# Four PSUM banks for the query tiles of the forgetting attention, and head means of seven query tiles as two f32r products

**Profile.** One profiled execution on the slowest core, in us unless ns is written; L12 is line 12 of the kernel. 1 busy time (PEld: TensorE's weight loads), 2 busy tenths in 40 slices (PEclk: granted clock), 3 DMA queues, 4 the chain that ended last, 5 costly groups with the idle time before them and its releaser, 6 DMA issues.

```text
span 2841.9 us, 33702 instructions
## 1 busy us (share of the span) xinstructions
PE 2816.2 (99%) x13582; PEld 2266.8 (80%) x13582; DVE 1285.6 (45%) x2025; ACT 1161.4 (41%) x1832; POOL 1110.6 (39%) x505
## 2 busy tenths in 40 slices
PE   9999999999999999999999999999999999999999
PEld 7888887777778888888888778888887677888887
DVE  5343353655554365334234445343337666443433
ACT  4233234565555534333235554333245565333323
POOL 4444443222235334444432224444443334444443
PEclk9999999999999999999999999999999999999999
DMA  4443242222223223333321113333222333332322
GB/s 162 154 141 122 94 151 68 80 78 80 81 78 120 81 74 98 99 99 105 102 77 52 59 39 104 97 97 121 92 86 88 110 114 98 97 97 97 115 93 82
DMA packets 83363, 275.54 MB, mean 97 GB/s; under 512 B 14183, under 2 KB 20583, under 8 KB 82568
## 3 DMA queue, kind: packets, MB, share of 16 engines
q1 hardware_dynamic: 73292, 257.10, 28.1%
q0 software_dynamic: 9440, 15.16, 1.5%
q10 hardware_dynamic: 476, 1.12, 0.1%
HBM read 271.13 MB, written 10.58 MB: 99 GB/s over the span
## 4 chain that ended last, share of the span: by engine, by line
PE 94%; DVE 3%; ACT 2%; DMA 1%; issue 0%; POOL 0%; SPq 0%; ACTq 0%; DVEq 0%
PE bank L452 19%; PE bank L454 19%; PE bank L453 19%; PE bank L684 8%; PE bank L688 8%; PE bank L686 8%; PE bank L711 2%; PE bank L943 2%; PE bank L752 1%; PE bank L738 1%; PE bank L1081 1%; PE bank L914 1%; PE bank L1124 1%; PE bank L973 1%; PE bank L1113 1%; PE bank L844 1%
## 5 line engine op out<-in xcount | busy, mean ns | idle before, releaser
L2504 POOL TENSOR_TENSOR w_lo<-raw,w_hi 128x1024 fp32r<-128x1024 f32 (+1 forms) x422 | 1073.4, 2546 | 1610.8 <-ACT w_hi L1229 1610.8
L1229 ACT ACTIVATE w_hi<-raw 128x1024 fp32r<-128x1024 f32 (+1 forms) x424 | 469.6, 1108 | 1238.5 <-PE bank L454 1045.8
L452 PE MATMUL bank<-a_hi,w_hi 128*128 128x512 f32 x1656 | 649.1, 392 | 0.0
L454 PE MATMUL bank<-a_lo,w_hi 128*128 128x512 f32 x1656 | 644.4, 389 | 0.0
L453 PE MATMUL bank<-a_hi,w_lo 128*128 128x512 f32 x1656 | 644.3, 389 | 0.0
L452 PEld LDWEIGHTS bank<-a_hi,w_hi 128*128 128x128 f32 x1656 | 310.9, 188 | 66.6 <-issue 2.4
L453 PEld LDWEIGHTS bank<-a_hi,w_lo 128*128 128x128 f32 x1656 | 311.0, 188 | 66.3 <-issue 2.4
L454 PEld LDWEIGHTS bank<-a_lo,w_hi 128*128 128x128 f32 x1656 | 310.9, 188 | 64.7
L684 PE MATMUL bank<-a_hi,w_hi 128*128 128x512 f32 x808 | 324.8, 402 | 3.0 <-DVE a_lo L1861 2.3
L688 PE MATMUL bank<-a_lo,w_hi 128*128 128x512 f32 x808 | 318.9, 395 | 0.0
L686 PE MATMUL bank<-a_hi,w_lo 128*128 128x512 f32 x808 | 317.5, 393 | 0.0
(11 more groups left out here) (334 smaller groups left out, 3446.3 us busy)
## 6 DMA issues: line engine op xcount, KB each, us to landing
raw<-in_w SPq DMA_DIRECT2D x360, 512.0 KB, 3.4
raw<-in_w SPq DMA_DIRECT2D x64, 704.0 KB, 4.1
bias_rows<-bias_table POOLq DMA_DIRECT2D x4, 2048.0 KB, 29.6
strip<-bias_rows SPq DMA_DIRECT2D x16, 448.0 KB, 4.1
cw<-in_cw POOLq DMA_DIRECT2D x4, 1024.0 KB, 6.3
terms<-forget_cumsum SPq DMA_DIRECT2D x8, 512.0 KB, 8.3
terms<-forget_cumsum SPq DMA_DIRECT2D x8, 384.0 KB, 6.6
x<-in_x_t SPq DMA_DIRECT2D x4, 512.0 KB, 8.1
```

The lines of the kernel that those rows point to most:

```text
L452: mm(dst, high[:, w], hi[:, kbase + b], start=start and b == 0, stop=False)
L454: last = mm(dst, high[:, w], lo[:, kbase + b], start=False, stop=stop and b == nk - 1)
L1229: act(w_hi[v % 3][:, 0:nk * P], raw[v % 5][:, 0:nk * P], ACT.Copy).then_inc(sem("w_hi_ready"), 1)
L2504: eng.tensor_tensor(w_lo[v % 5][:, 0:nk * P], raw[v % 5][:, 0:nk * P], w_hi[v % 3][:, 0:nk * P].bitcast(F32), ALU.subtract).then_inc(sem(" ...
```

**Old kernel.**

| what | value |
|---|---|
| time, median of three | 2843.3 us |
| the profiled execution | 2843.67 us, span 2841.9 us |
| TensorE busy | 2816.2 us (99%) |
| VectorE, ScalarE, GpSimd busy | 1285.6, 1161.4, 1110.6 us |
| granted clock of TensorE | 1.0 of full speed |
| f32r products of a unit, from start to start (timeline near 485 us) | 0.227 us |
| a subtraction from PSUM into f32r, 128x512 (L1822) | 0.68 us |
| TensorE's wait for a_lo at the gate's first product (L1070) | 0.7 us |

**Computes.**

```
y = xf * lax.rsqrt(jnp.mean(xf * xf, axis=-1, keepdims=True) + EPS)      # rmsnorm
...
q = rmsnorm(q.reshape(b, s, N_HEADS, HEAD_DIM), q_norm_g)                # block attention
...
kvf = hs @ shared_w_kvf                                                  # forgetting attention
k_sh = rms_norm(split_heads(kvf[..., :HD]), shared_k_norm_g)
f_logit = kvf[..., 2 * HD:].astype(jnp.float32) + shared_b_f.astype(jnp.float32)
f_cum = lax.cumsum(jax.nn.log_sigmoid(f_logit), axis=1).transpose(0, 2, 1)
q = rms_norm(split_heads(hn @ fox_w_q[j]), fox_q_norm_g[j])
```

**Modification.** Block attention, query tiles 5 to 11: ScalarE writes the square twice, in full into the bank of the mean and rounded to f32r into `square_hi`; VectorE subtracts (`square_low`); the head mean is two f32r products with an f32r copy of the constant matrix. ScalarE's root of the tile before now stands ahead of the squares and of the next weight rounding. Forgetting attention: query tiles use banks 0, 1, 2, 3, 0, 1, 2, 0; ScalarE's root of the tile before stands ahead of the square; the gate's product waits for `f_normed` 4 and chunk by chunk for `lo_done`; the mean of key tile 9 comes after 18 rather than 12 products of the first value tile. Two semaphores become one (left out below).

```diff
--- before.py
+++ after.py
...
@@ -157,6 +157,7 @@
         with ExitStack() as ph:
             raw_t = [sb(f"raw_t{i}", [P, S], F32, ph) for i in range(2)]
         p_hi = sb("p_hi", [P, 2, S], F32R)
+        square_hi, square_lo = p_lo[:, 0, :], p_lo[:, 1, :]
         vt = [sqtmp, sqsum]
         squares = [sqtmp, rstd]
         ple_squares = raw_t
@@ -202,6 +203,7 @@
                     wg_raw = sb("wg_raw", [P, NCH * 48], F32, ph3)
                     wg_hi = sb("wg_hi", [P, NCH * 48], F32R, ph3)
                     wg_lo = sb("wg_lo", [P, NCH * 48], F32R, ph3)
+                    mean_r = sb("mean_r", [P, P], F32R, ph3)
                 with ExitStack() as ph3:
                     prob = sb("prob", [P, 2, 10 * P], F32, ph3)
                     prob_t = sb("prob_t", [P, 5 * S], F32, ph3)
@@ -368,6 +370,7 @@
         z_at = [[0, 512, 1024, 896], [1536, 2048, 1280, 2432]]
         p_at = [0, 128, 384, 768]
         f_order = [3, 2, 0, 1]
+        fq_banks = [bank[b] for b in (0, 1, 2, 3, 0, 1, 2, 0)]
 
         early_out = {"sb_o": 6, "fox_o": 5}
 
@@ -568,9 +571,15 @@
                 def head_mean(g):
                     if g >= 2:
                         eng.wait_ge(sem("tile_taken"), tk + block_norms[g - 2] + 1)
-                    eng.wait_ge(sem("square_ready"), g + 1)
-                    mm(bank[4 + g % 2][:, :], cst("mean_head"), act_t[g % 2][:, :], start=True, stop=True)\
-                        .then_inc(sem("head_mean"), 1)
+                    if g < 5:
+                        eng.wait_ge(sem("square_ready"), g + 1)
+                        mm(bank[4 + g % 2][:, :], cst("mean_head"), act_t[g % 2][:, :], start=True, stop=True)\
+                            .then_inc(sem("head_mean"), 1)
+                    else:
+                        eng.wait_ge(sem("square_low"), g - 4)
+                        mm(bank[4 + g % 2][:, :], mean_r[:, :], square_hi, start=True, stop=False)
+                        mm(bank[4 + g % 2][:, :], mean_r[:, :], square_lo, start=False, stop=True)\
+                            .then_inc(sem("head_mean"), 1)
 
                 def hidden(kv):
                     if kv == 1:
@@ -1035,9 +1044,9 @@
                 uq, uk, uo = U0["fox_q"], U0["fox_kv"], U0["fox_o"]
 
                 def query(t):
-                    if t >= 3:
-                        eng.wait_ge(sem("f_normed"), t - 2)
-                    yield from unit_steps(uq + t, bank[t % 3][:, :], b_hi, b_lo,
+                    if t >= 4:
+                        eng.wait_ge(sem("f_normed"), t - 3 if t < 7 else 5)
+                    yield from unit_steps(uq + t, fq_banks[t][:, :], b_hi, b_lo,
                                           split_base["attn1_norm"] if t == 0 else None)
 
                 def key(c):
@@ -1064,8 +1073,9 @@
 
                 def gate():
                     eng.wait_ge(sem("gate_w_split"), 2)
-                    eng.wait_ge(sem("lo_done"), 2 + split_base["shared_norm"] + NCH)
+                    eng.wait_ge(sem("f_normed"), 4)
                     for b in range(NCH):
+                        eng.wait_ge(sem("lo_done"), 2 + split_base["shared_norm"] + b + 1)
                         w = slice(b * NH, (b + 1) * NH)
                         mm(bank[3][0:NH, :], wf_hi[:, w], a_hi[:, b], start=b == 0, stop=False)
                         mm(bank[3][0:NH, :], wf_lo[:, w], a_hi[:, b], start=False, stop=False)
@@ -1149,7 +1159,7 @@
                         scores(0)
                         turn_v(0)
                     advance(keys)
-                    advance(vals, 12)
+                    advance(vals, 12 if c else 18)
                     head_mean(9 + c)
                     turn(c, 0)
                     turn(c, 1)
@@ -1363,6 +1373,14 @@
                     eng.wait_ge(sem("q_seen"), g + 1)
                     act(act_t[g % 2][:, :], bank[t % 4][:, :], ACT.Square).then_inc(sem("square_ready"), 1)
 
+                def square_parts(g):
+                    eng.wait_ge(sem("head_mean"), g)
+                    eng.wait_ge(sem("tile_taken"), tk + block_norms[g - 2] + 1)
+                    t = block_norms[g]
+                    eng.wait_ge(sem("q_seen"), g + 1)
+                    act(bank[4 + g % 2][:, :], bank[t % 4][:, :], ACT.Square)
+                    act(square_hi, bank[t % 4][:, :], ACT.Square).then_inc(sem("square_ready"), 1)
+
                 def head_root(g):
                     eng.wait_ge(sem("head_mean"), g + 1)
                     if g >= 2:
@@ -1442,12 +1460,13 @@
                 ahead("qkv0", 0, 10, 4)
                 turned_v(0)
                 ahead("qkv0", 0, 11, 4)
-                square(5)
+                act(mean_r[:, :], cst("mean_head"), ACT.Copy)
+                square_parts(5)
                 turned_v(1)
                 for t in range(12, 18):
+                    head_root(t - 7)
+                    square_parts(t - 6)
                     ahead("qkv0", 0, t, 4)
-                    square(t - 6)
-                    head_root(t - 7)
                 ahead("qkv0", 0, 18, 4)
                 head_root(11)
                 ahead("qkv0", 0, 19, 4)
@@ -1626,7 +1645,7 @@
                     if g >= 2:
                         eng.wait_ge(sem("f_normed"), g - 1)
                     eng.wait_ge(sem("f_seen"), g + 1)
-                    act(act_t[g % 2][:, :], bank[g % 3 if g < 8 else 5][:, :], ACT.Square).then_inc(sem("f_squared"), 1)
+                    act(act_t[g % 2][:, :], (fq_banks[g] if g < 8 else bank[5])[:, :], ACT.Square).then_inc(sem("f_squared"), 1)
 
                 def head_root(g):
                     b = bank[4 if g < 8 and g % 2 else 7]
@@ -1668,10 +1687,10 @@
                 root("shared")
                 for t in range(NCH):
                     ahead("fox_q", 0, t, 4)
+                    if t:
+                        head_root(t - 1)
                     square(t)
                     high_parts("shared_norm", a_hi, S, (0, 1) if t == 0 else range(t + 1, min(t + 2, NCH)), split_banks)
-                    if t:
-                        head_root(t - 1)
                 gate()
                 head_root(7)
                 ahead("fox_kv", 0, 0, 4)
@@ -1980,6 +1999,11 @@
                     wait("unit_done", u + t + 1)
                     eng.tensor_tensor(bank[t % 4][:, :], bank[t % 4][:, :], rstd[:, :], ALU.mult).then_inc(sem("q_seen"), 1)
 
+                def square_low(g):
+                    wait("square_ready", g + 1)
+                    eng.tensor_tensor(square_lo, bank[4 + g % 2][:, :], square_hi.bitcast(F32), ALU.subtract)\
+                        .then_inc(sem("square_low"), 1)
+
                 def gate_seen():
                     wait("gates_raw", 1)
                     eng.tensor_tensor(bank[7][0:48, :], bank[7][0:48, :], rstd[0:48, :], ALU.mult)\
@@ -1994,7 +2018,7 @@
                                              op0=ALU.mult, op1=ALU.mult).then_inc(sem("tile_taken"), 1)
 
                 def key_normed():
-                    wait("kcmp_root", 1)
+                    wait("kcmp_act", 2)
                     wait("cmp_cleared", 3)
                     for p in range(2):
                         r = slice(64 * p, 64 * p + 64)
@@ -2034,9 +2058,11 @@
                 value_in(0)
                 value_in(1)
                 seen(5)
+                square_low(5)
                 for g in range(6, 12):
                     seen(g)
                     normed(g - 1)
+                    square_low(g)
                 normed(11)
                 value_in(2)
                 value_in(3)
@@ -2321,7 +2347,7 @@
                     eng.tensor_tensor(b, b, rstd[:, :], ALU.mult).then_inc(sem("f_seen"), 1)
 
                 def tile(g):
-                    return bank[g % 3 if g < 8 else 5][:, :]
+                    return (fq_banks[g] if g < 8 else bank[5])[:, :]
 
                 def normed(g):
                     b = bank[4 if g < 8 and g % 2 else 7]
```

More of the change, by code:

```diff
@@ L596, in key_mean @@
                 def key_mean():
-                    eng.wait_ge(sem("ksq_ready"), 1)
+                    eng.wait_ge(sem("kcmp_act"), 1)
                     mm(bank[7][:, 0:2 * NCMP], cst("mean_head"), csq[:, 0, :], start=True, stop=True)\
@@ L1381, in key_square @@
                     eng.wait_ge(sem("kcmp_raw"), 1)
-                    act(csq[:, 0, :], bank[6][:, 0:2 * NCMP], ACT.Square).then_inc(sem("ksq_ready"), 1)
+                    act(csq[:, 0, :], bank[6][:, 0:2 * NCMP], ACT.Square).then_inc(sem("kcmp_act"), 1)
                 def key_root():
@@ L1386, in key_root @@
                     own(act(csq[:, 1, :], bank[7][:, 0:2 * NCMP], ACT.Ln, bias=epsc[:, 0:1]))
-                    act(csq[:, 1, :], csq[:, 1, :], ACT.Exp, scale=-0.5).then_inc(sem("kcmp_root"), 1)
+                    act(csq[:, 1, :], csq[:, 1, :], ACT.Exp, scale=-0.5).then_inc(sem("kcmp_act"), 1)
                 def value_copy():
```

**Predicted.** TensorE, busy for 99% of the span, was taken to bound the kernel in both places. Block attention 2.7 us and forgetting attention 5.4 us off 2843.3 us gave 2835.2 us, range 2833.3 to 2838.0.

**Effect.** Change in run time: -0.23%.

The changed kernel takes 2836.51 us (median of seven, 2835.80 to 2840.62) beside 2843.6 us of the kernel before: 7.1 us less. The ratio of the times is 0.9977, with a 95% interval of 0.9968 to 0.9986, so the kernel is faster by a little over 0.2%.

What follows compares the result with a forecast made beforehand.

Steps and rivals of the forecast that it cites:

- why query tiles stood 6.73 us apart: Forgetting attention: third-last tile's bank still being normalized; four banks and the root directly behind the mean remove 3.2 us.
- the wait of 1.7 us in front of a head mean: Forgetting attention, put at first key tile: VectorE reaches forget gate about 2 us earlier, so 1.5 of 1.9 us goes.
- The gate: Forgetting attention: the gate's wait for a_lo gives 0.7 us more.
- The block attention: Two f32r products save 0.43 us per mean, 3.0 us for seven tiles; less 0.3 for late weight loads, 2.7 us.
- nothing behind was limited by anything else: Whole kernel: all of the 2.7 and 5.4 us gains lie on TensorE's chain, with no other limit behind.
- The slower way that did not come: Block attention: low half costs 2.4 us, seven means each 1.6 us late, about 2846 us; slower by over 0.2%: 0.03.

**Why the prediction was right in its time and wrong about the banks.**

**Main cause.** Of the 7.1 us gained, the larger part comes from one reordering on ScalarE in the forgetting attention: with nothing but the root (Ln and Exp) of a query tile put in front of the square of the next, the kernel of before took 2838.97 instead of 2843.22 us, 4.25 us less. The f32r head means of the block attention alone gave 2.0 us (2841.62 beside 2843.59; the interval of the ratio, 0.9983 to 1.0002, just takes in no change, but the trace shows 2.3 us won there), and with the second key tile's mean put back behind 12 products the changed kernel lost 1.1 us (2837.62), with a wait of 1.28 us in its trace. The three add up to about 7.3 us. The fourth bank gave nothing: with three banks again the changed kernel took 2836.19 us.

**The time.** The forecast was 2835.2 us, range 2833.3 to 2838.0, and faster; 2836.51 us was measured. TensorE's list was indeed the bound: each wait that went from it shortened the span.

**The step that failed: why query tiles stood 6.73 us apart.** The forecast put this down to a bank that was still being normalized, as the wait in the trace names it, and named as the cure four banks and the root directly behind the mean, without parting the two. The bank was only where the delay surfaced; the root's place alone was the cure. VectorE and ScalarE ran in a closed loop of 6.7 us a tile, slower than TensorE's 6.32, because the root of a tile stood behind the square of the next in ScalarE's list. With four banks but the root in its old place the kernel took 2841.37 us, VectorE kept its 6.7 us rounds, and the eighth query tile waited 2.95 us; with three banks and the root in front nothing waited. The size was right all the same, 3.2 us from the second mean to the seventh in the traces, but by luck as far as the cause goes: either view reads it off the same distances.

**A second step that failed: the wait of 1.7 us in front of a head mean.** The forecast placed it at the first key tile and expected it to go because VectorE would reach the forget gate 2 us earlier. In the trace before, VectorE stood idle for 0.39 us in front of its scaling of the gate's result, waiting for TensorE, so it was no longer late there, and the first key tile's mean waits 0.22 us in the traces before and after. The 1.7 us stood at the second key tile, behind the scaling of the softmax terms (4.2 us on VectorE). They went because its mean was put behind 18 products instead of 12: with 12 again, 1.28 us of wait came back. The wait also moves with the time at which a DMA brings the terms that GpSimd adds the mask to: they were there 8.48 us after the first key tile's mean in the kernel before (wait 1.71 us), 8.32 us with the forgetting attention left as it was (1.56), 8.05 us with 12 products again (1.28) and 7.72 us with the root in front alone (0.91). What moved the DMA stays open. The term was 1.5 us and 1.2 us were won, as a new wait of 0.3 us for the probabilities' copies followed; that it came near is luck, since what the forecast counted on is not what won it.

**The gate.** 0.7 us was forecast for its wait on the shared norm's low parts, and 0.9 us was won between the means around it, because VectorE now made them in time: with the root in front alone, and the gate still asking for all low parts at once, the wait was gone.

**The block attention.** The forecast that two f32r products save 0.43 us of a mean of 0.88 us was close: a projection with its mean went from 6.32 to 5.95 us, 0.37 us a tile and 2.6 us in seven tiles with what the last one frees. A mean of 0.88 us is 3.9 times the 0.227 us between f32r products. The Trainium skill, "FP8 and Floating Point Precision", section "TensorE Precision Notes", gives "True FP32: 4 passes through PE array"; the trace agrees with its 3.9. What the forecast left out is the end of the stretch: it held that nothing behind was limited by anything else, but the transposes of the next value tile wait for VectorE, which still normalizes the last query tile at its old pace. Side by side, the traces show 2.64 us gained behind the last mean and 0.26 us of it lost at the transposes, so 2.4 us where 2.7 were forecast; run alone, the part gave 2.0 us, 2.3 us in its trace. In the two timelines the product before the transposes starts at 514.87 and 512.69 us, the transposes at 515.10 and 513.16: 0.23 us apart before, 0.47 after.

**The slower way that did not come.** It was feared that the new subtraction for the low half would take 2.4 us, as other subtractions into f32r do, and stall each mean. It took 0.68 us and ended 0.35 us before it was wanted. The Trainium skill, "SBUF — State Buffer", section "SBUF: two separate sides", says that a VectorE instruction with two SBUF inputs contends with GpSimd's reads for a shared port pair. The trace agrees: the new subtraction reads one operand from PSUM and ran its 0.68 us wholly within a 2.40 us subtraction of GpSimd, while the feed-forward's low half of the same size, which reads both operands from SBUF, averages 2.14 us over 88 of them, but takes 0.69 us in the four during which GpSimd runs nothing.

**What to carry to other kernels.**

When a tile period is a little longer than the bounding engine needs, look for a closed loop between the other engines before blaming the buffer that the wait names: write down one round in order of time, add it up, and see which item waits in an in-order list behind something it does not need. Another buffer lets the fast engine run ahead of such a loop for a tile but does not shorten it, and the delay comes back later (here 2.95 us at the tile without a spare bank); moving two lines did. An operation that shortens the bound also shortens the time that the others have: check the last tile, where the next stage waits for the slow engine at its old pace.

**What had not been expected of the hardware.**

A single wait can cost about twice its length. With four banks and the root behind the square, TensorE waited 2.95 us, and the next head mean came 6.0 us late; before the wait the granted clock was 1.00 (2.4 GHz), and in the 7 us from 2197 us on it was 0.52, mostly at the half level (1.2 GHz). The products behind the wait stood 0.43 us apart instead of 0.227, and the clock alone cost about 2.4 us more on 12 of them; from 2204 us on it was 0.99. The Trainium skill, "TensorE: Matmul & The Clock Gate", section "What's actually happening", describes a gate that passes half or all of the pulses of a 2.4 GHz clock, depending on how busy the array has been; the trace agrees: from 2198 to 2204 us the granted clock is 0.50, and 0.43 us is 1.9 times 0.227.
